# Later places for attention turns and scores among the value products, and one vector sum behind a weight's low part

**Profile.** The page is one execution under the profiler, slowest core; times in us unless marked ns, Lnnn a source line. Parts: engine busy times, 40 slices in busy tenths (PEclk is TensorE's granted clock), DMA queues, the critical chain, the costliest instruction groups (busy, mean ns, idle before and its releaser), DMA issues.

```text
span 301.4 us, 4509 instructions; the slowest of 8 cores (298.1 to 301.4 us)
## 1 busy us (share of the span) xinstructions
PE 281.0 (93%) x1723; PEld 216.7 (72%) x1723; DVE 203.5 (68%) x331; ACT 180.1 (60%) x287; POOL 73.7 (24%) x60
## 2 busy tenths in 40 slices
PE   0799999999999999999899999999999999999980
PEld 0578888998899996788679998645464659667530
DVE  0178564936763405668646468999989898989855
ACT  2593726161590052384857459798979797793631
POOL 0036000989993007200000000303034260200000
PEclk9999999999999999999999999999999999999997
DMA  6998763719144094995146999999999999999201
GB/s 169 300 298 223 242 191 89 218 67 247 32 139 141 2 243 107 277 285 163 26 156 210 300 336 306 342 299 296 311 315 272 331 347 285 320 341 345 101 0 35
DMA packets 47506, 65.62 MB, mean 218 GB/s; under 512 B 1889, under 2 KB 27881, under 8 KB 47485
## 3 DMA queue, kind: packets, MB, share of 16 engines
q1 hardware_dynamic: 46207, 63.33, 68.7%
q10 hardware_dynamic: 1278, 2.01, 3.3%
HBM read 65.04 MB, written 0.29 MB: 217 GB/s over the span
## 4 chain that ended last, share of the span: by engine, by line
PE 81%; DVE 7%; DMA 4%; ACT 4%; issue 3%; SPq 1%; DVEq 0%; ACTq 0%
PE bank L801 53%; PE bank L901 5%; DMA raw_late<-in_window 4%; PE bank L948 4%; PE bank L949 3%; PE bank L1064 2%; PE bank L941 2%; DVE w_lo L574 2%; PE bank L755 2%; PE bank L697 2%; ACT w_hi L1117 2%; PE bank L737 1%; PE bank L743 1%; PE bank L932 1%; PE bank L710 1%
## 5 line engine op out<-in xcount | busy, mean ns | idle before, releaser
L801 PE MATMUL bank<-w_hi,h_parts 128*128 128x256 f32 (+2 forms) x368 | 66.0, 282 | 0.0
L574 DVE TENSOR_TENSOR w_lo<-raw_ring,w_hi 128x2048 fp32r<-128x2048 f32 (+1 forms) x15 | 34.3, 2285 | 33.2 <-ACT w_hi L1117 20.1
L801 PEld LDWEIGHTS bank<-w_hi,h_parts 128*128 128x128 f32 (+1 forms) x368 | 52.0, 174 | 2.1 <-issue 1.6
L801 PE MATMUL bank<-h_parts,w_hi 128*128 128x512 f32 x160 | 53.0, 413 | 0.7 <-DVE h_parts L1653 0.7
L801 PE MATMUL bank<-w_lo,h_parts 128*128 128x256 f32 (+2 forms) x184 | 50.1, 275 | 0.0
L801 PEld LDWEIGHTS bank<-h_parts,w_hi 128*128 128x128 f32 x160 | 29.7, 195 | 7.8 <-issue 2.5
L801 PE MATMUL bank<-h_parts,w_lo 128*128 128x512 f32 x80 | 32.0, 401 | 0.0
L801 PEld LDWEIGHTS bank<-w_lo,h_parts 128*128 128x128 f32 (+1 forms) x184 | 31.8, 173 | 0.0
L1881 POOL TENSOR_TENSOR conv_y<-conv_y 128x128 f32<-128x128 f32 x11 | 17.7, 1613 | 54.1 <-DVE conv_y L1507 54.1
L1117 ACT ACTIVATE w_hi<-raw_ring 128x2048 fp32r<-128x2048 f32 x15 | 28.6, 1910 | 0.0
L1507 DVE SCALAR_TENSOR_TENSOR conv_y<-bank,conv_cols,conv_y 128x64 f32<-128x64 f32 x88 | 20.5, 278 | 1.3 <-ACT conv_y L1183 0.5
(11 more groups left out here) (268 smaller groups left out, 610.1 us busy)
## 6 DMA issues: line engine op xcount, KB each, us to landing
raw_ring<-in_w_in SPq DMA_DIRECT2D x10, 1024.0 KB, 6.7
raw_late<-in_w_up SPq DMA_DIRECT2D x6, 1024.0 KB, 10.2
raw_ring<-in_w_up SPq DMA_DIRECT2D x6, 1024.0 KB, 11.9
raw_more<-in_w_up SPq DMA_DIRECT2D x4, 1024.0 KB, 7.0
raw_ring<-in_w_in SPq DMA_DIRECT2D x6, 512.0 KB, 6.7
raw_ring<-in_w_out SPq DMA_DIRECT2D x3, 1024.0 KB, 6.5
raw_more<-in_w_down SPq DMA_DIRECT2D x3, 1024.0 KB, 16.2
raw_ring<-in_w_down SPq DMA_DIRECT2D x3, 1024.0 KB, 15.9
```

Source lines behind the costliest of these rows:

```text
L574: ins = eng.tensor_tensor(lo_of(u)[:, cols], raw_of(u)[:, cols], hi_of(u)[:, cols].bitcast(F32), ALU.subtract)
L801: mm = pe.matmul(dst, *((x, w) if weights_move else (w, x)), start=first and n == 0, stop=last and n == 2)
```

**Timings so far.**

- median of 3 runs: 303.69 us
- the profiled execution, its own time: 303.43 us
- its span on the slowest core (cores: 298.1 to 301.4): 301.4 us
- TensorE matmul busy: 281.0 us (93%)
- VectorE busy: 203.5 us (68%)
- ScalarE busy: 180.1 us (60%)
- share of TensorE in the chain that ended last: 81%
- DMA engines, slices from about 166 to 279 us: 9 tenths or more busy in each
- after 150 us, idle TensorE in the list of its waits: 0.9 us for the exponentials, 0.4 us for `res_rows`

**Reference program.**

```python
h = rms_norm(x, norm_mix)
qa, ka, va, qb, fb, ib, gb, qc, kc, vc = split(h @ w_in)        # 1024 x 3840
mix = concat([dilated_attention(qa, ka, va), hgrn2(qb, fb, ib, gb), moba_attention(qc, kc, vc)])
x = x + mix @ w_out                                             # 1024 x 1024
u = causal_dwconv(rms_norm(x, norm_ffn) @ w_up)                 # 1024 x 5632
ug, uv = split(u, 2)
x = x + (silu(ug) * uv) @ w_down                                # 2816 x 1024
x = x + sigmoid(rms_norm(x, norm_ple) @ w_pg) * (p @ w_pe)
return rms_norm(x, norm_final)
```

**Change tried.** In the late value products the turns of heads 6 to 9 and the scores of heads 8 to 11 stand two or three places further down, and the turn of head 10 two. VectorE and ScalarE keep their orders there. Near the end, VectorE sums the first half of y one unit later: behind the low part of unit 50 instead of ahead of it.

```diff
-    13: {8: [("q_turn", 12)], 15: [("score", 6)], 18: [("score", 7)], 21: [("turn", 6), ("score", 8)],
-         24: [("turn", 7), ("score", 9)], 28: [("turn", 8), ("score", 10)], 31: [("turn", 9), ("score", 11)], 36: [("turn", 10)]},
+    13: {8: [("q_turn", 12)], 15: [("score", 6)], 18: [("score", 7)], 24: [("turn", 6), ("score", 8)],
+         27: [("turn", 7), ("score", 9)], 30: [("turn", 8), ("score", 10)], 33: [("turn", 9), ("score", 11)], 38: [("turn", 10)]},
...
             for u in range(PE_UNIT + 2 + AHEAD, N_UNITS):
-                if u == Y_ADD:
+                if u == Y_ADD + 1:
                     add_down(0)
                 if u == PG - 1:
                     gain_ple(0)
...
                 lo_here(u)
```

**Outcome.** Change in run time: -0.61%.

The changed kernel took 302.25 us (median of 11 runs) against 303.79 us before (11 runs): 1.54 us by the medians, and a ratio of 0.9939 (95% interval 0.9912 to 0.9966). It is faster, by less than 1%.

The account below looks back on a forecast made before the run. TensorE, 93% busy, was taken to bound the kernel at both places. The terms 0.9 + 0.16, about 1.1 us, less a tenth or two for weights, gave 303.69 - 0.9 = 302.8 us, range 301.7 to 304.1.

Parts of the forecast that it names:

- the main mechanism: Late value products: three places moved ahead of head 6's turn put about 1.04 us of ready work into TensorE's wait.
- The wait was put at 0.92 us: Turn of head 6: TensorE idle 0.92 us until the exponential begun at 149.22 is finished; 0.9 us goes.
- No new wait at heads 7 to 11: Other turns keep three places or more between them, about 1.04 us, enough for head 7 before; no new wait expected.
- Unit 50's low part costs TensorE 0.16 us: Near the end: TensorE starts unit 50 at 272.42 instead of 272.26, behind VectorE's late low part; 0.16 us lost.
- A tenth or two lost to weights that come no earlier: DMA engines 9 tenths busy up to 279 us: an earlier TensorE may meet unmoved weights; a tenth or two let go.
- The slower side, a later low part behind head 11's logits: Head 11's score, 0.7 us further down, delays VectorE's next low part and the output projection, nothing won back: 304.4 us.

**Why the prediction was right, and which sizes were off.**

The measured 302.25 us lies in the predicted range of 301.7 to 304.1 us, 0.55 us under the predicted 302.8 us, and the main mechanism is the one that was forecast. Lying in the range says little by itself, as the range also holds 303.69 us, which would be no gain at all; what bears the forecast out is the place where the time went. The main cause: TensorE, which sets the end, waited at the turn of head 6 for an exponential, and the change put three more places of products, 0.35 us each, into that wait. It gave 1.05 us of the 1.41 us that the stretches show (21.58 to 20.53 us, mean of the cores from the score of head 6 to the turn of head 11). With the turns and scores moved alone this stretch took 20.55 us; with them left in place and VectorE taking the logits of head 6 ahead of a low part, so that the exponential came earlier, it took 20.50 us; with the turns of heads 6 and 7 moved by one place it took 21.23 us, a third of the way.

- *The wait was put at 0.92 us.* Filling it gave 1.05 us. The step that was mis-sized is this term: 0.92 us is the time from the modelled end of the last product (148.89 + 0.28 = 149.17) to the start of the turn at 150.09, but in that stream the next matmul starts 0.12 us after such a product, not 0.28 us (after the change, 152.29 to 152.41). By starts, on core 1, the turn came 1.20 us behind the product before the change and 0.17 us after it: 1.03 us. Of the 1.20 us, 0.12 us are the pace, so the wait was 1.08 us long; three places, 1.04 us, all but filled it, and on three of the eight cores 0.05 us of it is left. That three places fit the wait so closely is luck, as they had been set against 0.92 us. The Trainium skill ("Perfetto Trace Analysis", section "Tensor Engine Instruction (MATMUL, LD_WEIGHTS)") says that a matmul's reported end is estimated, from the size of the instruction and an SBUF delay, and not observed; this trace fits that, as products with a duration of 0.28 us are followed 0.12 us later, but does not prove it.
- *No new wait at heads 7 to 11.* Right: after the change the turns of heads 7 to 11 start 0.12 us behind the product ahead of them on every core, so three places between turns were enough.
- *Unit 50's low part costs TensorE 0.16 us.* Too small: the sum's place gave 0.27 us up to the first turn of y and 0.09 us between the two turns of y. The first product of unit 50 paid 0.10 us more than its wait, since its weight load stands behind the wait too and is no longer hidden under the product before (with the turns moved alone, load and product both start at 270.79 to 270.80 us, and the next product 0.33 us later instead of 0.23). The Trainium skill ("TensorE: Matmul & The Clock Gate", section "Step-by-step: what each phase is for") says that weight loads can be pulled ahead of running matmuls; the trace agrees where nothing is awaited: after the change the load of unit 50's first product starts at 271.15 us, 0.22 us ahead of it. The 0.09 us is the same cost at unit 52, which the prediction had not seen: on core 1 the second product there came 0.33 us behind the first before the change (276.83 to 277.16) and 0.24 us after it (275.69 to 275.93).
- *A tenth or two lost to weights that come no earlier.* Too much. In the profile after, one core of eight lost time here: between the second turn of y and the last gate product it took 11.91 us instead of 11.40 us, the other seven 11.40 us, which makes 0.06 us on the mean. It waited for the weight of unit 55, the second gate unit, which landed there 133.08 us behind the score of head 6, against 133.20 us before the change. On the mean of the cores that weight did come earlier: 131.18 us behind the score instead of 132.21 us; its transfer was issued earlier too, 114.27 us behind the score instead of 115.15 us.
- *The slower side, a later low part behind head 11's logits.* It did not happen: on core 1 that low part began 12.83 us after the score of head 6 before the change (145.63 to 158.46) and 12.46 us after it (145.81 to 158.27).

So the net gain of 0.9 us (0.92 + 0.16, less a tenth or two) should have been 1.05 + 0.36 - 0.06 = 1.35 us; all three terms were off to the same side. The measured 1.54 us, with an interval of 0.34% to 0.88% of the time (1.0 to 2.7 us), agrees with that; what lies between 1.35 and 1.54 us is within it, and no run tells it apart from the work ahead of the change, whose length alone moved single profiles by up to 1.0 us.

**What to carry to other kernels.**

Where one engine bounds the kernel and waits for a chain of others, ready work can be moved into the wait, or the chain's late link moved ahead; each gave the same microsecond here, as each took away the same wait; the two together were not tried. Size such a wait from starts, with the pace of the instructions around it, and count the load that is no longer hidden. To see a gain of a tenth of a per cent, cut the traces of all cores at fixed instructions: 0.3 us showed on all eight cores where the times of ten runs could not show it.

**What the runs showed of the hardware that was not expected.**

The weights of the last units are close to the edge. The DMA engines are 9 tenths or more busy in every slice from 165 us to 278 us. Before the change ScalarE already waited for the weight of unit 55, the second gate unit, on five of the eight cores, for up to 1.30 us, and TensorE did not have to wait there on any. On core 4 of the changed kernel ScalarE waited 3.24 us for it:

```profile
277.84 1.91 ACT L1117 ACTIVATE w_hi_over_input<-raw_ring 128x2048 fp32r<-128x2048 f32 x1 [3.24 <-DMA raw_ring<-in_w_pg]
```

then VectorE for ScalarE:

```profile
279.79 2.29 DVE L574 TENSOR_TENSOR w_lo_over_input<-raw_ring,w_hi_over_input 128x2048 fp32r<-128x2048 f32 x1 [0.78 <-ACT w_hi_over_input L1117]
```

and TensorE for VectorE:

```profile
282.13 0.50 PE L948 MATMUL bank<-w_hi_over_input,ple_x 128*128 128x512 f32 x1 [0.44 <-DVE w_lo_over_input L574]
```

With the sum of y moved alone, three cores did so, and the last stretch was 0.35 to 1.02 us longer on them; with two turns moved by one place, one core did, 0.61 us longer. So the wait does not grow with what a kernel saves ahead of it, and the landing differs from core to core by more than the change moves TensorE: before the change it came 131.28 to 133.20 us behind the score of head 6.

On the mean of the cores this weight comes earlier when TensorE does. In the three kernels without the wait at the turn of head 6 (the changed one, the turns and scores moved alone, VectorE's logits taken early) unit 55's weight landed 131.1 to 131.3 us behind the score of head 6 on the mean of the cores; in the three with that wait, or two thirds of it, 132.2 to 133.0 us. With the turns and scores moved alone, and with the logits taken early, no core waited there, though TensorE came a microsecond earlier. The 0.36 us of the sum of y is saved behind the issue of that transfer (on core 1 before the change the issue is at 260.9 us, the sum at 268.8 us), too late to bring it forward; whether a further microsecond saved there would be waited for, no run tried.
